# Routing with tokens on the output partitions, a fifth down unit, and the rotation tables built by VectorE

## The edit

VectorE builds the rotation table of each tile itself, ahead of that tile. The output projection takes the columns in the outer loop and the tokens in the inner one; the first token tile is turned for the router between the two halves of its last group, and its logits are computed with tokens on the partitions. The selection reads unscaled logits in PSUM, and the scale is applied in the exponential. A gate and up unit is stored with the gate half first, so that each half is loaded when its own slot is free. Down weights get a fifth place, half of it in the memory of x, and half of the fourth place is loaded earlier. One pick of slots goes ahead of the first gathered copy. Arena offsets move to make room.

```diff
-UNITS_A, UNITS_B = 3, 4
+UNITS_A, UNITS_B = 3, 5
...
-        first_gate_up = at(13632, A_UNIT)
-        summed = at(13632, TT, D)
+        first_gate_up = at(13824, A_UNIT)
+        fifth_down = [at(9472, 2 * D), x[:, :, :].rearrange("p t d -> p (t d)")]
+        summed = at(13824, TT, D)
         last_down = [ssm_w[:, 0:4, :, :].rearrange("p i m s -> p (i m s)"), hT[:, :, :].rearrange("p c s -> p (c s)")]
...
-                    elif k == 0:
+                    elif n == 0:
                         sp.wait_ge(modulated, upto(l, modulated, 2 * STILES))
                         sp.wait_ge(o_psum, upto(l, o_psum, 4))
-                    else:
-                        sp.wait_ge(free_a[2 * k - 2], (l + 1) * A_FIRST)
-                        sp.wait_ge(free_a[2 * k - 1], (l + 1) * A_FIRST)
                     for u, w in enumerate((w_gate, w_up)):
+                        if 0 < n < UNITS_A:
+                            sp.wait_ge(free_a[2 * k - 2 + u], (l + 1) * A_FIRST)
                         sp.dma_start(gate_up_unit(k)[:, :, u, :], w[lq, :, :, c:c + D]).then_inc(gate_up_loaded[k], 16)
...
-                        sp.wait_ge(y_used, upto(l, y_used, STILES))
-                        sp.wait_ge(logitsT_psum, upto(l, logitsT_psum, 1))
+                    elif k == 4:
+                        sp.wait_ge(gather_ready, upto(l, gather_ready, 2))
+                        sp.wait_ge(squares2, upto(l, squares2, TT))
+                        sp.wait_ge(xg_ready, upto(l, xg_ready, TT))
+                        sp.wait_ge(rank_psum, upto(l, rank_psum, 1))
...
-                            sp.dma_start(last_down[i][:, 0:2 * D].rearrange("p (e n) -> p e n", e=2),
-                                         w_down[lq, :, 2 * i:2 * i + 2, c:c + D]).then_inc(down_loaded[k], 16)
+                            if n == 3:
+                                if i == 0:
+                                    continue
+                                sp.wait_ge(logits_psum, upto(l, logits_psum, 1))
+                            load_down_half(n, i)
+
+                def load_down_half(n, i):
+                    dst = (last_down, fifth_down)[n % UNITS_B - 3][i]
+                    sp.dma_start(dst[:, 0:2 * D].rearrange("p (e n) -> p e n", e=2),
+                                 w_down[l * NQUAD + n // 2, :, 2 * i:2 * i + 2, n % 2 * D:(n % 2 + 1) * D]).then_inc(down_loaded[n % UNITS_B], 16)
...
                 load_a_cols(A_OUT, layer_at["out"], 0)
                 load_gate_up(0)
                 load_a_cols(A_OUT + 1, layer_at["out"], 512)
+                sp.wait_ge(y_used, upto(l, y_used, STILES))
+                load_down_half(3, 0)
                 load_gate_up(1)
                 load_down(2)
                 load_gate_up(2)
                 load_down(3)
+                load_down(4)
                 load_gate_up(3)
                 for n in range(4, NUNIT, 2):
                     load_gate_up(n)
                     load_gate_up(n + 1)
-                    load_down(n)
+                    if n > 4:
+                        load_down(n)
                     load_down(n + 1)
 
...
             build_turns(0, [turn_tmp[0][:, i, :] for i in range(4)])
+            pool.drain().then_inc(turns_built, 1)
 
             for l in range(DEPTH):
-                lo, hi = turn_tab[:, 0, :, :, :], turn_tab[:, 1, :, :, :]
...
                 if l + 1 < DEPTH:
+                    pool.wait_ge(table_ready, upto(l, table_ready, 2 * STILES))
                     half = STILES * 16
                     build_turns(l + 1, [turn_tmp[1 + i // 2][:, i % 2 * half:(i % 2 + 1) * half] for i in range(4)])
                     pool.drain().then_inc(turns_built, 1)
...
                     act.activation(squared2[:, tt, :], x[:, tt, :], ACT.Square, scale=D ** -0.5, accum_out=norm[:, 1, tt:tt + 1]).then_inc(squares2, 1)
-                    if tt == 0:
-                        for c in range(KC):
-                            act.wait_ge(h2T_psum, upto(l, h2T_psum, c // 4 + 1))
-                            act.activation(hT[:, c, 0:P], bank(4 + c // 4, c % 4 * P, (c % 4 + 1) * P), ACT.Copy,
-                                           scale=g_ffn[:, c:c + 1]).then_inc(h2T_sbuf, 1)
-                act.wait_ge(logitsT_psum, upto(l, logitsT_psum, 1))
-                act.activation(logitsT[0:ROUTE, :], psum[0:ROUTE, 0, 0:SEQ], ACT.Copy).then_inc(logitsT_sbuf, 1)
+                    act.wait_ge(h2T_psum, upto(l, h2T_psum, 2 * tt + 2))
+                    for c in range(4, KC):
+                        act.activation(hT[:, c, tt * P:(tt + 1) * P], bank((5, 3)[tt], c % 4 * P, (c % 4 + 1) * P), ACT.Copy,
+                                       scale=g_ffn[:, c:c + 1]).then_inc(h2T_high_sbuf, 1)
                 act.wait_ge(picked, upto(l, picked, 1))
-                act.activation(expo, expo_in, ACT.Exp).then_inc(expo_ready, 1)
+                for tt in range(TT):
+                    act.activation(expo[:, tt, :], expo_in[:, tt, :], ACT.Exp, scale=norm[:, 7, 6 + tt:7 + tt]).then_inc(expo_ready, 1)
 
...
+                def table(j):
+
+                    lo, hi = turn_tab[:, 0, :, :, :], turn_tab[:, 1, :, :, :]
+                    a = bc(hi[:, :, j, :], 3, 16)
+                    for k, dst in enumerate((tab_u, tab_v)):
+                        b = bc(bc(lo[:, k, j, :], 1, 16), 1, 2)
+                        TTN(dst.rearrange("p i (a b) -> p i a b", b=16), a, b, ALU.mult).then_inc(dve_chain, done.add())
+                    dve.wait_ge(dve_chain, done.n)
+                    TTN(turn[:, j % 2, 0, :], tab_u[:, 0, :], tab_v[:, 1, :], ALU.subtract).then_inc(table_ready, 1)
+                    TTN(turn[:, j % 2, 1, :], tab_u[:, 1, :], tab_v[:, 0, :], ALU.add).then_inc(table_ready, 1)
+
                 def drive(j):
 
+                    table(j)
                     cos, sin = (bc(turn[:, j % 2, i, :], 1, 2) for i in range(2))
...
+                dve.wait_ge(turns_built, l + 1)
+                dve.wait_ge(ssm_wT_psum, upto(l, ssm_wT_psum, 4))
                 tile(0)
...
                     dve.wait_ge(out_psum, upto(l, out_psum, tt + 1))
                     STT(out=x[:, tt, :], in0=banks((2, 6)[tt], 2), scalar=0.5, in1=x[:, tt, :], op0=ALU.mult, op1=ALU.add).then_inc(x_mixed, 1)
-
-                for c in range(KC):
-                    dve.wait_ge(h2T_psum, upto(l, h2T_psum, 2 + c // 4 + 1))
-                    TS(hT[:, c, P:], bank(2 + c // 4, c % 4 * P, (c % 4 + 1) * P), g_ffn[:, c:c + 1], None, ALU.mult).then_inc(h2T_sbuf_second, 1)
-                dve.wait_ge(squares2, upto(l, squares2, TT))
-                rsqrt(done, norm[:, 7, 6:6 + TT], norm[:, 1, 0:TT])
-
+                    dve.wait_ge(h2T_psum, upto(l, h2T_psum, 2 * tt + 1))
+                    TTN(hT[:, 0:4, tt * P:(tt + 1) * P], bank((4, 2)[tt]).rearrange("p (c s) -> p c s", c=4), bc(g_ffn[:, 0:4], 2, P),
+                        ALU.mult).then_inc(h2T_low_sbuf, 1)
+                    dve.wait_ge(squares2, upto(l, squares2, tt + 1))
+                    rsqrt(done, norm[:, 7, 6 + tt:7 + tt], norm[:, 1, tt:tt + 1])
 
                 def red(dst, src, op):
                     dve.tensor_reduce(dst, src, AXX, op).then_inc(dve_chain, done.add())
                     dve.wait_ge(dve_chain, done.n)
 
+                logits = bank(0, 0, 64 * TT).rearrange("p (t n) -> p t n", t=TT)[:, :, 0:ROUTE]
+                lg, le = logits[:, :, 0:EG], logits[:, :, EG:].rearrange("p t (g e) -> p t g e", g=EG)
                 dve.wait_ge(logits_psum, upto(l, logits_psum, 1))
-                for tt in range(TT):
-                    TS(logits[:, tt, :], bank(0, tt * 64, tt * 64 + ROUTE), norm[:, 7, 6 + tt:7 + tt], None, ALU.mult).then_inc(dve_chain, done.add())
-                dve.wait_ge(dve_chain, done.n)
-                lg, le = logits[:, :, 0:EG], logits[:, :, EG:].rearrange("p t (g e) -> p t g e", g=EG)
                 v = [r1[:, i, :] for i in range(16)]
                 def over(ap):
...
-                TTN(at_max, lg, bc(v[0], 2, EG), ALU.is_equal).then_inc(dve_chain, done.add())
-                TTN(over(rt[:, 17, :, :]), le, bc(r4[:, 0, :, :], 3, EPG), ALU.is_equal).then_inc(dve_chain, done.add())
                 TTN(expo_in[:, :, 0:EG], lg, bc(v[0], 2, EG), ALU.subtract).then_inc(dve_chain, done.add())
                 TTN(over(rt[:, 16, :, :]), le, bc(r4[:, 0, :, :], 3, EPG), ALU.subtract).then_inc(dve_chain, done.add())
...
-                STT(out=low4, in0=idx4, scalar=-64.0, in1=at_max, op0=ALU.add, op1=ALU.mult).then_inc(dve_chain, done.add())
-                TTN(low, idx8, is1, ALU.mult).then_inc(dve_chain, done.add())
+                STT(out=low4, in0=expo_in[:, :, 0:EG], scalar=0.0, in1=idx4, op0=ALU.is_equal, op1=ALU.mult).then_inc(dve_chain, done.add())
+                STT(out=low, in0=shifted, scalar=0.0, in1=idx8, op0=ALU.is_equal, op1=ALU.mult).then_inc(dve_chain, done.add())
...
+                oh1, oh2, routed, tmp = (rt[:, i, :, :] for i in (1, 2, 3, 5))
```

(110 more changed lines are left out.)

## The program it belongs to

```python
x = x + merged @ w_out[l]
h = rmsnorm(x, norm_ffn_g[l])
# hier_moe(h):
g_prob = softmax(t @ w_router_group)            # 4 groups
g_idx = argmax(g_prob)
g_w = take_along_axis(g_prob, g_idx)
e_prob = softmax(take_along_axis(t @ w_router_expert, g_idx))   # 8 experts of the group
top_w, top_i = lax.top_k(e_prob, 2)
top_w = top_w / sum(top_w) * g_w
for e in range(32):
    hidden = silu(t @ w_exp_gate[e]) * (t @ w_exp_up[e])
    out = out + (hidden @ w_exp_down[e]) * combine[:, e:e + 1]
# s5_branch: states of a complex diagonal recurrence over positions, by a scan
```

## The kernel as it stood

| what | value |
|---|---|
| median of 3 runs | 973.41 us (967.72 to 973.68) |
| profiled execution | 974.31 us, span 972.5 us |
| TensorE, VectorE, GpSimd busy | 83%, 41%, 17% of the span |
| DMA moved in the span | 258.04 MB; 396 to 410 GB/s in the slices of the experts |
| layer 0: first output-projection matmul starts | 235.87 us |
| its second token tile starts | 253.88 us |
| second tile of x mixed, VectorE starts | 267.92 us |
| router matmuls start | 270.45 us |
| VectorE's chain of the inverse root | 272.11 to 274.5 us |
| logits scaled by VectorE | 274.95 us |
| first reduce of the selection | 275.41 us |
| routed experts of all tokens written | 279.29 us |
| first matmul of the first gate and up unit | 287.14 us |
| next gate and up load is issued | 290.85 us |
| last gate and up load of layer 0: wait for it | 454.82 to 479.31 us |

### Profiler output for the unedited kernel

The page is one execution under the profiler, slowest core; times in us unless marked ns, Lnnn a source line. Parts: engine busy times, 40 slices in busy tenths (PEclk is TensorE's granted clock), DMA queues, the critical chain, the costliest instruction groups (busy, mean ns, idle before and its releaser), DMA issues.

```text
span 972.5 us, 10267 instructions
## 1 busy us (share of the span) xinstructions
PE 811.4 (83%) x4032; PEld 401.0 (41%) x4032; DVE 397.2 (41%) x794; ACT 179.2 (18%) x439; POOL 166.7 (17%) x224
## 2 busy tenths in 40 slices
PE   6697989998989966776689989899898996867666
PEld 5453435543455422333156444454345451333222
DVE  5869996603052201110048999771305220111001
ACT  3022315320021100000021233453001110000000
POOL 3445532500000000000053555220000000000000
PEclk9798999998999979988799999999999997887789
DMA  9820422079269999999995223124956799999994
GB/s 267 273 104 0 174 86 87 1 274 398 106 259 396 408 409 409 408 409 410 409 324 200 87 82 130 50 86 162 391 224 259 293 409 410 409 409 409 409 409 173
DMA packets 94163, 258.04 MB, mean 265 GB/s; under 512 B 22352, under 2 KB 24480, under 8 KB 93600
## 3 DMA queue, kind: packets, MB, share of 16 engines
q1 hardware_dynamic: 92800, 257.28, 68.9%
q10 hardware_dynamic: 1312, 0.06, 0.1%
HBM read 256.27 MB, written 1.05 MB: 265 GB/s over the span
## 4 chain that ended last, share of the span: by engine, by line
SPq 33%; PE 33%; DVE 16%; DMA 10%; issue 4%; ACT 2%; PEldq 1%; PEld 1%; DVEq 0%
SPq L557 20%; PE psum L1592 11%; PE psum L1944 6%; SPq L574 6%; DMA arena<-in_w_exp_up 5%; DMA ringA<-in_w_out 4%; SPq L581 3%; SPq L577 3%; PE psum L2005 2%; PE psum L1994 2%; DVE arena L1274 2%; DVE arena L1273 1%; PE psum L1744 1%; DVE arena L1281 1%; PE psum L1731 1%
## 5 line engine op out<-in xcount | busy, mean ns | idle before, releaser
L1592 PE MATMUL psum<-ringA,hT 128*128 128x512 f32 (+1 forms) x384 | 153.6, 557 | 0.8 <-issue 0.8
L2005 PE MATMUL psum<-ringA,arena 128*32 128x512 f32 x640 | 92.4, 732 | 52.0 <-DMA ringA<-in_w_exp_up 50.6
L708 POOL TENSOR_TENSOR arena<-turn_tab 128x512 f32<-128x512 f32 x64 | 76.2, 1211 | 158.8 <-DVE ringB L1290 155.1
L1509 DVE SCALAR_TENSOR_TENSOR arena<-arena,psum 128x256 f32<-128x256 f32 x16 | 6.7, 421 | 235.2 <-ACT arena L997 235.2
L1592 PEld LDWEIGHTS psum<-ringA,hT 128*128 128x128 f32 x384 | 70.1, 194 | 78.9 <-issue 78.9
L2005 PE MATMUL psum<-arena 128*32 128x512 f32 x384 | 58.6, 765 | 36.9 <-DMA arena<-in_w_exp_up 36.9
L1592 PE MATMUL psum<-ringA,arena 128*128 128x512 f32 (+1 forms) x176 | 75.6, 588 | 1.4 <-ACT arena L820 1.1
L2005 PEld LDWEIGHTS psum<-ringA,arena 128*32 128x32 f32 x640 | 26.5, 130 | 117.3 <-issue 117.3
L1994 PE MATMUL psum<-arena 128*128 128x128 f32 x512 | 64.2, 286 | 6.7 <-issue 4.0
L1994 PEld LDWEIGHTS psum<-arena 128*128 128x128 f32 x512 | 61.6, 201 | 19.2 <-issue 19.2
L1944 PE MATMUL psum<-ringA,hT 128*128 128x512 f32 x128 | 60.6, 634 | 5.9 <-DMA ringA<-in_w_out 5.4
(11 more groups left out here) (253 smaller groups left out, 1027.3 us busy)
## 6 DMA issues: line engine op xcount, KB each, us to landing
ringA<-in_w_exp_gate SPq DMA_DIRECT2D x20, 2048.0 KB, 23.6
ringA<-in_w_exp_up SPq DMA_DIRECT2D x20, 2048.0 KB, 23.6
ringB<-in_w_exp_down SPq DMA_DIRECT2D x16, 2048.0 KB, 23.8
ringA<-in_w_in SPq DMA_DIRECT2D x24, 1024.0 KB, 8.2
arena<-in_w_exp_gate SPq DMA_DIRECT2D x12, 2048.0 KB, 23.8
arena<-in_w_exp_up SPq DMA_DIRECT2D x12, 2048.0 KB, 23.7
arena<-in_w_exp_down SPq DMA_DIRECT2D x8, 2048.0 KB, 23.7
ringA<-in_w_glu SPq DMA_DIRECT2D x8, 1024.0 KB, 8.8
```

The source lines that it names most:

```text
L708: pool.tensor_tensor(dst.rearrange("p i (a b) -> p i a b", b=16), a, b, ALU.mult).then_inc(pool_chain, done.add())
L1592: last = mm(dst, lhs(c), rhs(c), start=c == 0, stop=c == n - 1, **kw)
L2005: last = mm(psum[e * SLOT:(e + 1) * SLOT, par, :], gathered[:, c0 + c, e * SLOT:(e + 1) * SLOT], unit[:, e, :, c, :], start=c0 + c == 0, s ...
```

## A guess before measuring

The experts' weights, on a queue that never rests from the first returned place, were taken to bound each layer's second half. About 9.8 us a layer, twice, plus about 1 us: some 20 us, giving 953 us, range 945 to 963.

## On the chip

Run time went down by 2.7%.

The changed kernel takes 944.29 us (median of 4 runs, 943.97 to 946.83) against 973.54 us (median of 4 runs, 967.72 to 973.98); the ratio is 0.973, with a 95% interval of 0.9701 to 0.9759.

What follows compares the result with a forecast made beforehand.

Steps and rivals of the forecast that it cites:

- the fifth place for down weights: Before each layer's experts: 2 MB more loaded into idle DMA time, worth 5.1 us at 410 GB/s.
- the output projection and the routing: Between mixer and experts, each layer: 2.7 us less waiting for output weights, and routed experts another 2 us earlier.
- the tables: Rotation tables moved to VectorE, on the path of the mixer: 0 to 1 us gained in a layer.
- nearly cancel: Mixer tiles: 0.6 us less for each in contention against 2 us more for each that was alone.
- A tile with its own table: Mixer tile on VectorE building its own table: 6.6 us, against 7.3 beside a working GpSimd and 4.6 alone.
- The wait for the output weights: Output projection: its first group needs only half the weights, taking off 2.7 of 5.4 us waited in two layers.
- Turning and routing the first tokens earlier: Router and selection: first token tile handled inside the projection and fewer operations bring routed experts forward by 2 us.

## Afterwards

### Why the prediction was right in its direction and too small

The forecast was 953 us, 20.5 us less; the measured 944.29 us is 29.3 us less and lies just under the range of 945 to 963. The main cause of the measured outcome is that the experts of each layer, whose loads are bound by the weight queue, start earlier and with 2 MB more loaded: the last gate and up load lands 20.7 us earlier in layer 0 and 31.0 in layer 1. What brings that about is three parts. In the two profiled executions, 30.3 us apart, the fifth place for down weights accounts for 9.1 us, the output projection and the routing for 10.7, and the tables for about 7, all of it in layer 0; another 4.7 are a higher granted clock over matmuls that the change doesn't touch, and 1.4 are lost again behind the last loads. The first two parts were sized about right (10.2 and 9.4 forecast). The tables, forecast at 0 to 2 us in all, and the clock, not forecast, make up the rest of the difference.

- **The tables, forecast at 0 to 1 us a layer, gave about 7 us in layer 0 and nothing in layer 1.** The step that failed was that, on the path of the mixer, VectorE's relief from working beside GpSimd and the work of the tables that it takes over "nearly cancel". It looked only at the tiles of the state-space branch. Before the first tile VectorE prepares the input weights, on the path of everything behind, and GpSimd built the first two tables in just that stretch: a VectorE operation on 256 elements took 0.94 us there, and takes 0.42 with GpSimd idle. The attention's first projection matmuls moved from 42.03 to 35.68 us. With only those two tables given back to GpSimd the kernel took 950.9 us instead of 944.3, and these matmuls started at 42.23 us again. With all tables given back it took 956.0 us, and the output projection of layer 0 started 7.3 us late. In the kernel before, the tables on VectorE alone gave 9.2 us (5.8 to 11.7 by the interval). Between those matmuls and the third output block of the state-space branch the changed kernel gained another 2.24 us; 1.4 of it is the first group of 32 projection matmuls, 10.41 us instead of 11.82, and that is the clock: with the same tables on VectorE this group took 9.24 us with the longer wait for output weights put back and 11.52 us with four places for down weights.
- **For the tiles themselves the estimate held.** A tile with its own table was estimated at 6.6 us against 7.3 in contention and 4.6 alone; in the changed kernel one takes 6.76 us, from the first operation of its table at 99.75 us to that of the next one's at 106.51. From the projection matmuls to the third output block layer 1 takes 95.21 us after and 95.24 before.
- **The fifth place for down weights, forecast at 5.1 us a layer, gave 4.7 in layer 0 and 4.1 to 4.4 in layer 1.** From the first gate and up unit on, the queue is the limit: 407 GB/s between 275 and 440 us. Between 270 and 276 us, where TensorE works on that unit, the changed kernel moves 343 GB/s; the same kernel with four places still moves 3 GB/s until 279 us, 4.7 us into that unit, and took 952.6 us.
- **The wait for the output weights, forecast at 2.7 us a layer, gave 2.2 and 2.35 before the first matmul, and more behind it.** After that wait TensorE ran at a lower granted clock, 0.83 in layer 0: 32 projection matmuls took 16.89 us there and 15.67 in layer 1, and 14.00 at 1.00. With only the wait for both halves of the output weights put back the changed kernel took 949.65 us; the wait grew by 2.6 us and the 16 matmuls behind it from 7.11 to 8.80. The forecast counted the wait and left out the clock that follows it.
- **Turning and routing the first tokens earlier, forecast at 2 us a layer, took 2.0 and 2.25 us from the stretch it was estimated for.** From the end of the projection to the gather matmuls it was 13.9 us and is 11.9 in layer 0, and 14.1 and 11.9 in layer 1. The projection itself became shorter as well, 30.45 us instead of 32.0 in layer 0 and 30.8 in layer 1, though eight transposes now lie inside it; that is the clock of the point above.
- **1.6 us a layer are the clock again and no merit of the code.** The 32 gather matmuls ahead of the first gate and up unit took 5.44 us in both layers before and 3.81 in both after. They wait 1.33 us for VectorE in every kernel here, and took 5.2 to 5.4 us in three variants that left them alone (tables on GpSimd, two tables on GpSimd, four places) and 3.81 in the one with the longer wait for output weights. In layer 0 the granted clock over them was 0.69 in the kernel before, 0.71 in the variant with two tables on GpSimd and 1.00 in the changed kernel. No run shows what decides whether the clock is low just there; an edit elsewhere changes it. With this the differences of the single variants carry 1 to 3 us of uncertainty each, and need not add up to the whole. The clock is low in more places than the account of the kernel before had it: there it was 1.00 in 13 of the 40 slices of the span, not in most.

The Trainium skill, in "SBUF — State Buffer", section "SBUF: two separate sides", says that VectorE operations with two SBUF inputs and GpSimd operations that read SBUF exclude each other for a whole instruction, and that the one that comes second blocks fully. The trace agrees as far as it goes: with two tables on GpSimd, VectorE's products of 256 elements with two SBUF inputs go from 0.42 to 0.94 us while GpSimd's run; the products that read PSUM come after GpSimd's last operation there, so that they show nothing of this. The Trainium skill's "TensorE: Matmul & The Clock Gate", section "What's actually happening", says that the clock is halved by default and released by activity, at a point that varies between runs. The trace agrees: the granted clock was 0.81 over the 16 projection matmuls behind 2.99 us of standing still and 1.00 over the same matmuls behind 0.34 us, and over the same gather matmuls it was 0.71 in one variant and 1.00 in another. These are means over stretches at the lower and the full clock, 1.2 and 2.4 GHz.

What stays open: how much of the 4 to 5 us between the output projection and the first gate and up unit belongs to which of its edits. No run undid the routing order alone. Nor did one undo alone the loading of gate and up by halves or the earlier half of the fourth place for down weights; with both in and the fifth place out, the stretch from the first gate and up unit to the last load took 192.11 and 191.85 us, against 192.10 and 192.18 before the change.

### What to carry to other kernels

When work moves off an engine that shares memory access with another, look for every stretch in which the two ran side by side, not only the loop that the work belongs to; the stretch that feeds everything else is worth the most, and a builder that runs "ahead of need" may run just there. In a stretch bound by one weight queue, each megabyte loaded into the idle time before it is worth its own transfer time, if a place can be found for it. Price a wait of TensorE with the slower matmuls behind it.

### What the runs showed of the hardware

- GpSimd's early tables cost VectorE more than VectorE now spends on them: with only two tables given back to GpSimd, VectorE's preparation of the input weights ended 5.3 us late and the first projection matmuls started 6.55 us late. VectorE itself builds these tables in about 2 us each (1.28 us for the two products of 512, 0.42 for each of the two combinations).
- A stall of 3 us of TensorE was followed by a stretch at a granted clock of 0.81, in which 16 matmuls took 8.80 us instead of 7.11.
- The same 32 gather matmuls behind the same wait of 1.33 us took 3.81 us or 5.2 to 5.4, at a granted clock of 1.00 or about 0.7; what decides which is open. 1.6 us of a kernel's time can change hands through an edit that doesn't touch the place.
